# One 512-column load for the pool input weights, a second token block in two halves, and an earlier sample part

### What is the reference?

```python
hn = rmsnorm(x, g_mix)
z = hn @ w_in            # columns: u 512 | b 512 | c 512 | h 512 | gate_pool 1024 | gate_conv 1024
# pooling mixer: trailing windows 2/4/8/16 over four groups of 128 channels
d = window_mean(u) - u
pool = einsum('btgc,gcd->btgd', d, w_group) * scale
# gated short convolution, 3 taps, depthwise
v = c * h
conv = b * sum(w_conv[k] * v_ext[:, k:k + T] for k in range(3))
merged = sigmoid(gp) * (pool @ w_pool_up) + sigmoid(gc) * (conv @ w_conv_out)
x = x + merged @ w_o
# then a dense SwiGLU FFN and a gated per-layer embedding, each behind an rmsnorm
```

### Which lines change?

The two pool-input pieces of 256 columns become one of 512. Block 0 runs the first half of u for all four groups in a row, with tiles 2 and 3 normalised in between. The second block of 512 tokens becomes two blocks of 256, so there are six blocks; the next tiles' normalisation steps are listed for each block. The load of x tile 4 waits for the h piece as before, that of tile 5 no longer names it, and that of tile 6 waits for the b piece. The first sample channel group is issued right behind the last prompt block, and the other three one token block earlier than before; the sample rows' transposes are queued six ticks ahead instead of two or three. The load of the pool's second weight moves from behind block 0's u to the start of the third block. The 72 warming matmuls become 48 and 16, on either side of two small transposes.

```diff
-    WP = [(0, 256), (256, 512), (1024, 1536), (1536, 2048), (512, 1024)]
+    WP = [(0, 512), (1024, 1536), (1536, 2048), (512, 1024)]
...
-    wp_load(2); wp_load(3); wp_load(4)
-    NWARM = 72
+    wp_load(1); wp_load(2); wp_load(3)
+    warm(48)
...
+    warm(16)
...
-                x_load(t + NX1, [Rwp[3]] if t + NX1 < 6 else [])
+                x_load(t + NX1, [Rwp[3]] if t + NX1 == 6 else [])
...
-        if kind == "u":
-            return Rwp[0] if cc < 2 else Rwp[1]
-        return Rwp[{"c": 2, "h": 3, "b": 4}[kind]]
+        return Rwp["uchb".index(kind)]
+
+    BLK = [(0, 512), (512, 256), (768, 256), (1024, 512), (1536, 512), (2048, 128)]
+    LB = len(BLK) - 1
...
-            later.append([3, lambda: u_rows(g, 1)])
+            later.append([6, lambda: u_rows(g, 1)])
...
-        if sb == 4:
-            later.append([2, lambda: v_rows(cc, 1)])
+        if sb == LB:
+            later.append([6, lambda: v_rows(cc, 1)])
...
-    x_load(4, [Rwp[3]])
+    x_load(4, [Rwp[2]])
     n_step("a", 0)
     n_step("b", 0, "dve")
-    consts()
     n_step("a", 1)
     n_step("b", 1, "dve")
+    consts()
     n_step("c", 0); n_step("c", 1)
-    for g in range(2):
+    for g in range(4):
         g_u(g, 0, 0, 256, False)
-    for t in (2, 3):
-        n_step("a", t)
-    for t in (2, 3):
-        n_step("b", t, "dve")
-    for g in range(2, 4):
-        g_u(g, 0, 0, 256, False)
-    for t in (2, 3):
-        n_step("c", t)
+        if g == 0:
+            n_step("a", 2)
+            n_step("b", 2, "dve")
+        if g == 1:
+            n_step("a", 3)
+            n_step("b", 3, "dve")
+    n_step("c", 2); n_step("c", 3)
...
+    NS = {0: [{9: "a0", 10: "b0", 11: "a1", 12: "b1", 13: "c0", 14: "c1"}, 4],
+          1: [{1: "a0", 2: "b0", 4: "a1", 5: "b1", 7: "c0", 9: "c1"}, 6],
+          2: [{0: "a0", 1: "b0", 3: "a1", 4: "b1 c0", 6: "a2", 7: "b2 c1", 9: "a3", 10: "b3 c2", 13: "c3"}, 8],
+          3: [{0: "a0", 1: "b0", 3: "a1", 4: "b1 c0", 6: "a2", 7: "b2 c1", 9: "a3", 10: "b3 c2", 13: "c3"}, 12],
+          4: [{0: "a0", 1: "b0", 4: "c0"}, 16]}
...
-    for sb in range(4):
+    for sb in range(LB):
         run_sb(sb)
-    while later:
-        tick()
+
+    def last_blk(cc):
+        for k_ in "uchb":
+            do(k_, cc, LB)
+    last_blk(0)
...
-        if tb < 4:
-            for k_ in "uchb":
-                do(k_, tb, 4)
-        if tb == 3:
+        if tb < 3:
+            last_blk(tb + 1)
+        elif tb == 3:
             while later:
                 tick()
```

More of the change, by code:

```diff
@@ L363, in build_nc @@
     Rctm = Res(); Rctv = Res()
-    Rwp = [Res() for _ in range(5)]; Dwp = [em.newsem("dwp%d" % i) for i in range(5)]
+    Rwp = [Res() for _ in range(4)]; Dwp = [em.newsem("dwp%d" % i) for i in range(4)]
     Rwup = Res(); Dwup = em.newsem("dwup")
@@ L460, in build_nc @@
     mk_ident(identf, Ridentf)
-    wp_load(1)
     Rexp = Res()
@@ L464, in build_nc, with warm @@
     em.op("pool", "memset", dict(ap=epsc, constant=EPS), writes=[Rexp])
-    em.op("act", "activation", dict(out=hdbuf[:, 2:3], in_=epsc, func=AF.Square), reads=[Rexp], writes=[Res()])
-    wp_load(2); wp_load(3); wp_load(4)
-    NWARM = 72
-    for i in range(NWARM):
-        em.op("pe", "matmul", dict(out=psum[:, 6, 0:128], lhsT=ident[:, :], rhs=ident[:, :], start=True, stop=True),
-              reads=[Rident], writes=[Rps[6]], sig=(i == NWARM - 1))
+    em.op("act", "activation", dict(out=hdbuf[:, 2:3], in_=ident[:, 0:1], func=AF.Square), reads=[Rident], writes=[Res()])
+    wp_load(1); wp_load(2); wp_load(3)
+    def warm(n):
+        for i in range(n):
+            em.op("pe", "matmul", dict(out=psum[:, 6, 0:128], lhsT=ident[:, :], rhs=ident[:, :], start=True, stop=True),
+                  reads=[Rident], writes=[Rps[6]], sig=(i == n - 1))
+    warm(48)
     bq = 7
@@ L646, in gmm @@
         return b
+    us_t = lambda i: tbuf[i][:, 0:368].rearrange("p (s r) -> p s r", r=23)
     def tree(g, sb):
[L649 to L654, removed]
+        nb_ = BLK[sb][1]
+        if sb == LB:
+            n = 23
+            U = us(g); tv = [us_t(0), us_t(1)]; W = sj(wbuf[:, g, 0:128])
+            part = lambda ap, a, b: ap[:, :, a:b]
+        else:
+            n = 15 + nb_
+            U = ubuf[:, g, 0:n]; tv = [tbuf[0][:, 0:n], tbuf[1][:, 0:n]]; W = wbuf[:, g, 0:nb_]
+            part = lambda ap, a, b: ap[:, a:b]
         srcs = [(U, Ru[g]), (tv[0], Rt[0]), (tv[1], Rt[1]), (tv[0], Rt[0])]
@@ L663, in tree @@
             else:
-                dst, rdst = cut_(srcs[lvl + 1][0], lo, n), srcs[lvl + 1][1]
-            em.op("pool", "tensor_tensor", dict(out=dst, in0=cut_(src, lo, n), in1=cut_(src, lo - sh, n - sh), op=ALU.add),
+                dst, rdst = part(srcs[lvl + 1][0], lo, n), srcs[lvl + 1][1]
+            em.op("pool", "tensor_tensor", dict(out=dst, in0=part(src, lo, n), in1=part(src, lo - sh, n - sh), op=ALU.add),
                   reads=[rsrc], writes=[rdst])
             sh *= 2
-    us_t = lambda i: tbuf[i][:, 0:368].rearrange("p (s r) -> p s r", r=23)
     def dop(g, sb):
-        if sb == 4:
+        c0, n = BLK[sb]
+        tb = tb_of(c0 // 128)
+        if sb == LB:
             o_ = sj(pool_out[:, g, SEQ:NTOK]); w_ = sj(wbuf[:, g, 0:128]); u_ = us(g)[:, :, 15:23]
         else:
-            o_ = pool_out[:, g, sb * 512:sb * 512 + 512]; w_ = wbuf[:, g, :]; u_ = ubuf[:, g, 15:527]
+            o_ = pool_out[:, g, c0:c0 + n]; w_ = wbuf[:, g, 0:n]; u_ = ubuf[:, g, 15:15 + n]
         em.op("dve", "scalar_tensor_tensor", dict(out=o_, in0=w_, scalar=1.0 / wins[g], in1=u_, op0=ALU.mult, op1=ALU.subtract),
-              reads=[Rwn[g], Ru[g]], writes=[Rpo[g][sb]])
+              reads=[Rwn[g], Ru[g]], writes=[Rpo[g][tb]])
         if sb == 0:
@@ L698, in v_rows, with g_u @@
               reads=[Rps[b]], writes=[Rvst])
[L700 to L703, removed]
+    def g_u(g, sb, o0=0, n=None, last=True):
+        c0 = BLK[sb][0] + o0
+        n = n or BLK[sb][1]
+        if sb == LB:
             b = nb()
@@ L712, in g_u @@
         elif sb > 0:
-            em.op("act", "activation", dict(out=ubuf[:, g, 0:15], in_=ubuf[:, g, 512:527], func=AF.Copy),
+            em.op("act", "activation", dict(out=ubuf[:, g, 0:15], in_=ubuf[:, g, BLK[sb - 1][1]:BLK[sb - 1][1] + 15], func=AF.Copy),
                   reads=[Ru[g]], writes=[Ru[g]])
         b = gmm("u", g, c0, n)
-        if sb == 4:
+        if sb == LB:
             em.op("act", "activation", dict(out=us(g)[:, :, 15:23], in_=sj(psum[:, b, 0:128]), func=AF.Copy),
@@ L727, in g_u @@
             later.append([6 if sb == 0 else 3, lambda: dop(g, sb)])
-            if sb == 3:
+            if sb == LB - 1:
                 later.append([4, lambda: u_rows(g, 0)])
     def g_c(cc, sb):
-        n = NB[sb]
-        if sb == 4:
+        c0, n = BLK[sb]
+        if sb == LB:
             b = nb()
@@ L740, in g_c @@
         elif sb > 0:
-            em.op("act", "activation", dict(out=vbuf[:, cc, 0:2], in_=vbuf[:, cc, 512:514], func=AF.Copy),
+            em.op("act", "activation", dict(out=vbuf[:, cc, 0:2], in_=vbuf[:, cc, BLK[sb - 1][1]:BLK[sb - 1][1] + 2], func=AF.Copy),
                   reads=[Rv[cc]], writes=[Rv[cc]])
-        b = gmm("c", cc, CB[sb], n)
+        b = gmm("c", cc, c0, n)
         em.op("act", "activation", dict(out=csb[:, cc, 0:n], in_=psum[:, b, 0:n], func=AF.Copy),
@@ L747, in g_h @@
     def g_h(cc, sb):
-        n = NB[sb]
-        b = gmm("h", cc, CB[sb], n)
-        if sb == 4:
+        c0, n = BLK[sb]
+        b = gmm("h", cc, c0, n)
+        if sb == LB:
             vo = vs(cc)[:, :, 2:10]; hi = sj(psum[:, b, 0:128]); ci = sj(csb[:, cc, 0:128])
@@ L753, in g_h @@
         else:
-            vo = vbuf[:, cc, 2:514]; hi = psum[:, b, :]; ci = csb[:, cc, :]
-            v0 = vbuf[:, cc, 0:512]; v1 = vbuf[:, cc, 1:513]; v2 = vbuf[:, cc, 2:514]
+            vo = vbuf[:, cc, 2:2 + n]; hi = psum[:, b, 0:n]; ci = csb[:, cc, 0:n]
+            v0 = vbuf[:, cc, 0:n]; v1 = vbuf[:, cc, 1:1 + n]; v2 = vbuf[:, cc, 2:2 + n]
         em.op("dve", "tensor_tensor", dict(out=vo, in0=hi, in1=ci, op=ALU.mult), reads=[Rps[b], Rcs[cc]], writes=[Rv[cc]])
@@ L767, in g_h @@
         later.append([1, taps])
-        if sb == 4:
-            later.append([2, lambda: v_rows(cc, 1)])
-        elif sb == 3:
+        if sb == LB:
+            later.append([6, lambda: v_rows(cc, 1)])
+        elif sb == LB - 1:
             later.append([3, lambda: v_rows(cc, 0)])
     def g_b(cc, sb):
-        n = NB[sb]
-        b = gmm("b", cc, CB[sb], n)
+        c0, n = BLK[sb]
+        b = gmm("b", cc, c0, n)
         tick()
-        em.op("dve", "tensor_tensor", dict(out=conv_out[:, cc, CB[sb]:CB[sb] + n], in0=psum[:, b, 0:n], in1=csb[:, cc, 0:n], op=ALU.mult),
-              reads=[Rps[b], Rcs[cc]], writes=[Rco[cc][sb]])
+        em.op("dve", "tensor_tensor", dict(out=conv_out[:, cc, c0:c0 + n], in0=psum[:, b, 0:n], in1=csb[:, cc, 0:n], op=ALU.mult),
```

(29 more changed lines are left out.)

### Where does the old version spend its time?

The page is one execution under the profiler, slowest core; times in us unless marked ns, Lnnn a source line. Parts: engine busy times, 40 slices in busy tenths (PEclk is TensorE's granted clock), DMA queues, the critical chain, the costliest instruction groups (busy, mean ns, idle before and its releaser), DMA issues.

```text
span 1011.0 us, 15567 instructions; the slowest of 8 cores (1003.6 to 1011.0 us)
## 1 busy us (share of the span) xinstructions
PE 962.4 (95%) x5308; PEld 476.3 (47%) x5308; DVE 463.6 (46%) x613; ACT 275.8 (27%) x549; POOL 246.1 (24%) x281
## 2 busy tenths in 40 slices
PE   4879999899999999899999999999999999999995
PEld 3435445544444455444444444444444444445442
DVE  2456564322222258823626324512632452276886
ACT  2256754322222233321010111011011001155443
POOL 3403344334333310001010011010301410066332
PEclk8889999999999999999999999999999999999998
DMA  9953033038422374525044226033942600000433
GB/s 152 206 133 106 1 38 37 7 44 119 44 27 27 32 167 136 136 22 56 18 42 64 20 23 84 1 34 31 144 64 23 83 1 1 1 1 6 121 128 125
DMA packets 89084, 63.31 MB, mean 63 GB/s; under 512 B 68279, under 2 KB 76127, under 8 KB 88992
## 3 DMA queue, kind: packets, MB, share of 16 engines
q0 software_dynamic: 80064, 33.63, 28.1%
q1 hardware_dynamic: 8192, 28.15, 8.2%
q10 hardware_dynamic: 752, 0.55, 0.2%
HBM read 86.66 MB, written 9.50 MB: 95 GB/s over the span
## 4 chain that ended last, share of the span: by engine, by line
PE 90%; DMA 2%; POOL 2%; issue 2%; DVE 2%; ACT 1%; DVEq 0%; POOLq 0%; ACTq 0%
PE psum L90 90%; DMA t<-w_in 2%; DVE t L90 2%; POOL t L90 2%; ACT t L90 1%; DVEq L140 0%; POOL t L118 0%; DVEq L101 0%; POOLq L140 0%; ACT L90 0%; POOLq L101 0%; ACTq L101 0%; POOLq L167 0%
## 5 line engine op out<-in xcount | busy, mean ns | idle before, releaser
L90 PE MATMUL psum<-t,t 128*128 128x512 bf16 (+3 forms) x5236 | 956.9, 346 | 34.0 <-DMA t<-w_in 11.2
L90 PEld LDWEIGHTS psum<-t,t 128*128 128x128 bf16 (+1 forms) x5236 | 470.9, 99 | 519.6 <-issue 46.4
L90 DVE TENSOR_TENSOR t<-psum,t 128x1024 f32<-128x1024 f32 (+5 forms) x401 | 346.9, 869 | 463.3 <-PE psum L90 427.2
L90 ACT ACTIVATE t<-psum 128x512 f32<-128x512 f32 (+5 forms) x288 | 152.0, 532 | 617.3 <-PE psum L90 615.0
L90 POOL TENSOR_TENSOR t<-t,t 128x1 f32<-128x1 f32 (+4 forms) x93 | 110.7, 1195 | 237.2 <-DVE t L90 191.9
L118 POOL DMA_DIRECT2D t<-w_ffn_in x44 | 38.8, 889 | 334.2 <-PE psum L90 334.1
L90 ACT ACTIVATE t<-t 128x1024 bf16<-128x1024 f32 (+5 forms) x149 | 87.6, 592 | 64.9 <-DVE t L90 60.1
L90 POOL TENSOR_TENSOR t<-t 128x512 f32<-128x512 f32 (+8 forms) x51 | 49.9, 979 | 103.3 <-ACT t L90 95.8
L90 DVE SCALAR_TENSOR_TENSOR t<-t,t,t 128x512 f32<-128x512 f32 (+2 forms) x58 | 48.7, 841 | 14.3 <-POOL t L90 7.0
L90 ACT ACTIVATE t<-t,t 128x512 f32<-128x512 f32 (+2 forms) x33 | 27.6, 848 | 31.5 <-DVE t L90 31.5
L90 DVE TENSOR_TENSOR t<-t,t 128x1024 f32<-128x1024 f32 (+3 forms) x26 | 24.4, 939 | 3.1 <-DVE t L90 0.5
(11 more groups left out here) (13 smaller groups left out, 16.7 us busy)
## 6 DMA issues: line engine op xcount, KB each, us to landing
t<-xp SPq DMA_DIRECT2D x32, 512.0 KB, 4.4
t<-w_ffn_in POOLq DMA_DIRECT2D x44, 256.0 KB, 5.2
yp<-t SPq DMA_DIRECT2D x16, 512.0 KB, 2.6
t<-w_in POOLq DMA_DIRECT2D x16, 256.0 KB, 5.5
t<-w_ffn_out POOLq DMA_DIRECT2D x4, 1024.0 KB, 10.1
t<-w_in POOLq DMA_DIRECT2D x3, 1024.0 KB, 34.4
t<-w_o POOLq DMA_DIRECT2D x1, 2048.0 KB, 16.1
t<-w_ple_gate POOLq DMA_DIRECT2D x1, 2048.0 KB, 23.8
```

Source lines behind the costliest of these rows:

```text
L90: fn = (lambda eng, meth=meth, kw=kw: getattr(eng, meth)(**kw))
```

### How long did it take before?

| | |
|---|---|
| time, median of 3 runs | 1013.21 us (1011.0 to 1013.86) |
| profiled execution, its own time | 1012.55 us |
| its span (slowest core, 7) | 1011.0 us; cores 1003.6 to 1011.0 us |
| granted TensorE clock, by core | 0.979 to 0.984 |
| TensorE busy | 962.4 us, 95% |
| VectorE busy | 463.6 us, 46% |
| ScalarE busy | 275.8 us, 27% |
| GpSimd busy | 246.1 us, 24% |
| chain of waits | TensorE 90%, DMA 2%, GpSimd 2%, issue 2%, VectorE 2%, ScalarE 1% |

### Faster or slower?

Change in run time: -0.29%.

The changed kernel took 1009.61 us (median), the kernel before 1012.81 us in the runs beside it: a ratio of 0.9971, 95% interval 0.9961 to 0.9981. That is 3 us faster. The forecast was 996 us, faster by 17.

A forecast was written before the change was run, and what follows sets the result against it. TensorE, busy 95% of the span, was taken to bound the kernel. From 1013.2 us, 12 us for the start and 5 us for the sample part were subtracted: 996 us, range 989 to 1005.

The forecast's parts named there:

- The start: Start up to the second block: 14 us earlier, less 2 us for fixed work of the half blocks, net 12 us.
- way to slower: Piece lands near 33.5 us, half blocks stall by 12 us, sample part gains nothing: 1021 us; chance of slower 0.05.
- Landing of the one weight piece: Start: the single 512-column piece lands between 20 us and 27 us, put at 24 us.
- End of block 0 near 57 us: Block 0: from 24 us, pool products 7 us, c, h and b groups 21, transposes 2, lower clock 3.
- 14 us: Second block: its first half follows at once near 57 us, against 70.77 us before.
- The extra fixed work of the two half blocks on ScalarE and VectorE: Half blocks: more fixed work on ScalarE, already 7.50 of 10 us, and on VectorE, charged at 2 us.
- The 70.77 us: Kernel before: start of the first full-size products of the second block, from which the start's gain was counted.
- Sample part, 5 us net: Sample tokens: waits on ScalarE and VectorE go, about 5 us, plus 1 us of clock, less 1 us uncovered group.
- uncovered first sample group: Sample part: placing the first sample group without cover may cost 1 us.
- 1 us more from a clock that no longer falls: Sample part: 1 us gained on top of the waits because the clock no longer falls.

### Why was the prediction wrong?

**Main cause.** The gain of 3 us is the sample part's (its groups issued earlier, its rows' transposes queued further ahead). Put alone into the kernel before, it made it 0.9962 of its time (0.9946 to 0.9978); the change without it stood at 1.0007 (0.9998 to 1.0017). The start, which was to bring 12 us, brought nothing, because the second block in two halves gave its lead back: its latest start over the cores came 8.7 us earlier (70.8 to 62.1 us), it took 38.7 us instead of 31.7 us on average, and at the third block a lead of 1.0 us was left (102.3 to 101.3 us). The prediction had named a stall of the half blocks, of 12 us, in its way to slower, beside a late weight piece and a sample part without gain, and gave slower a chance of 0.05.

**Landing of the one weight piece: right, and better than assumed.** It was put at 24 us; the first products of u started at 20.3 to 21.8 us on the eight cores.

**End of block 0 near 57 us: 5 us too early.** The half block started at 61.4 us on average, though the weights came 3 us sooner than assumed. The sum counted products, transposes and clock, and no waits. Between the b groups at the end of block 0 stand the transposes of x tiles 4 and 5, and on the slowest core TensorE waits 2.02 us and 2.89 us for them. They wait for ScalarE, whose scaling of the second of these tiles started at 56.70 us, right behind the tile's reciprocal on VectorE (56.45 us), which came behind two taps: a hand-over of the same kind as in the half blocks. So the earlier start was worth 8.7 us on the latest core, not 14 us.

**The extra fixed work of the two half blocks on ScalarE and VectorE, charged at 2 us: the step that failed.** It was 7 us, of which 5.4 us is TensorE standing idle; about 1 us of the rest is the transposes of two more tiles. The mechanism was named, its size was guessed from ScalarE's busy share instead of being worked out. Halving the tokens halved TensorE's time for a product group (eight products took 1.73 us with 512 columns and 0.87 us with 256), but not the others' for theirs: a tap on VectorE went from 750 to 543 ns, its scaling on ScalarE from 722 to 502 ns, a copy of 15 columns stayed at 199 ns. Groups of instructions by form in that stretch (count, busy time, mean ns of one, idle before, releaser), the kernel before:

```profile
L90 DVE SCALAR_TENSOR_TENSOR t<-t,t,t 128x512 f32<-128x512 f32 x6 | 4.5, 750 | 1.0 <-ACT t L90 0.7
...
L90 ACT ACTIVATE t<-t,t 128x512 f32<-128x512 f32 x4 | 2.9, 722 | 5.3 <-DVE t L90 5.3
```

and the changed kernel:

```profile
L90 DVE SCALAR_TENSOR_TENSOR t<-t,t,t 128x256 f32<-128x256 f32 x14 | 7.6, 543 | 4.1 <-ACT t L90 3.3
...
L90 ACT ACTIVATE t<-t,t 128x256 f32<-128x256 f32 x7 | 3.5, 502 | 6.7 <-DVE t L90 6.7
```

Each of the two engines waits for the other in front of just these instructions (3.3 and 6.7 us). And the half blocks took two more tiles to normalise (six instead of four), which the undivided block had got done before it began; comparing the start of a block that needs two tiles with the start of one that needs four counts that work as saved. Against 33.5 us of TensorE's work, VectorE then has 24.0 us and ScalarE 25.5 us to do (16.1 and 18.9 us before), in one line of hand-overs. Leaving out only the taps' work in the half blocks (the scaling on ScalarE and the two multiply-adds on VectorE, none of TensorE's) cut them from 38.7 to 34.0 us, TensorE's idle time from 5.4 to 2.2 us, and the kernel from 0.9971 to 0.9925 of the time before. Leaving the block undivided took its time back to 31.3 us with no idle time, and the kernel to 0.9954.

The Trainium skill, "VectorE: DVE Perf Modes", section "The TRN2 errata — SBUF-src ops pay a fixed extra latency per instruction", says that operations of VectorE and ScalarE on SBUF pay a fixed cost per instruction, and advises tiles of 512 elements or more. The trace agrees: with half the columns the tap kept 72% of its time (543 of 750 ns) and the scaling 70% (502 of 722 ns), where a cost in proportion to the columns would have left half.

**Busy time alone does not explain it; the order is argued.** Neither engine was full: ScalarE worked 25.5 of 38.4 us, and stood idle 6.7 us in front of its tap scalings for VectorE's results. Moving half of the crowded normalisation into the first half block changed nothing (0.9972, idle 5.7 us). In front of the longest wait, 2.58 us, a reciprocal of a normalisation started 1.0 us after its input was there, behind two taps and a product; that much of the wait is the order of VectorE's work. No run changed the order and left the work as it was, so how much of the 5.4 us order accounts for is not shown. That transfers were late is excluded: inside the half blocks no engine's idle time ended with a DMA, on any core. The waits view of the changed kernel, 62 to 100.5 us (released by: us in total, times, longest):

```profile
PE psum L90 <- ACT t L90: 3.2, 3, 2.6
PE psum L90 <- DVE t L90: 1.7, 2, 1.4
```

**The slowest core.** The 70.77 us that the sum started from was the latest of eight cores (63.7 to 70.8 us); the others had less to gain. In the changed kernel all cores start the second block within 1.4 us, and the mean core reaches the third block 1.7 us later than before.

**Sample part, 5 us net: held, within the interval.** Alone it measured 3.8 us (1 - 0.9962, of 1012.7 us; the interval reaches from 2.2 to 5.5 us). In the trace it is 2.3 us up to the second column chunk: the waits of 0.9 us went, and new ones came, 1.74 us in the uncovered first sample group and 0.79 and 0.92 us in the second, where 1 us had been charged. The "1 us more from a clock that no longer falls" came as 1.5 us: the second column chunk took 23.6 us at a granted clock of 0.93 to 0.95 (all eight cores before) and takes 22.1 us at 1.00 (all eight cores, in the changed kernel and with the sample part alone). Together that is 3.8 us, as means over the cores. The long stretch behind varies from core to core: from the second column chunk to the end it is 806.7 to 811.0 us in the changed kernel.

**What stays open.** How much of the idle time VectorE and ScalarE cause each, what order alone costs, and whether the single piece with an undivided block beats the sample part alone: 0.9954 (0.9938 to 0.9969) against 0.9962 (0.9946 to 0.9978) does not tell. On the mean core it reaches the third block only 1.0 us before the kernel before (97.4 against 98.4 us), so even the undivided block leaves little of the 12 us.

### What carries over to other kernels?

Cutting a block in half doubles the instructions that the other engines run once per block and group. Before doing it, add up those engines' work per half block at the durations of half-width instructions, with the work that moves into the block because it now starts earlier, and treat the sum as a chain if one engine's result is the next one's input. An earlier start is worth only what is left of it at the next common point: measure there, on the core that comes last, not at the start itself.

### What did the hardware show?

One weight piece for u evened the cores. With two pieces of 256 columns the products of the second piece could begin at 20.2 to 27.1 us by core, and at 21.7 to 26.5 us when the changed kernel got its two pieces back; with one piece of 512 all products of u could begin at 20.3 to 21.8 us (19.8 to 23.7 us over the other kernels with the single piece). For the last weight piece there is no such clear difference: it landed 37.8 to 43.7 us after its issue by core before, 36.0 to 39.9 us in the changed kernel, and 38.6 to 42.1 us in that with the undivided block.

In the stretch from 80 to 100 us of the changed kernel six cores show a granted clock of 0.91 and two show 1.00, with waits at the same places. Windows view, core 0 and core 4:

```profile
core 0: us, PE busy (x) PEld busy (x) DVE busy (x) ACT busy (x) POOL busy (x), PEclk, DMA share, GB/s
80.00:100.00 20.00, 15.73 (x142) 13.12 (x139) 13.21 (x27) 15.40 (x39) 6.83 (x11) 0.91 0.82 175
...
core 4: us, PE busy (x) PEld busy (x) DVE busy (x) ACT busy (x) POOL busy (x), PEclk, DMA share, GB/s
80.00:100.00 20.00, 14.10 (x142) 12.15 (x141) 12.50 (x27) 15.98 (x40) 6.78 (x11) 1.00 0.74 169
```

The same 142 products kept TensorE busy for 15.73 us on core 0 and for 14.10 us on core 4, yet core 4 was no sooner through: its half blocks took 39.5 us, those of core 0 38.4 us. It only stood idle longer (6.8 us against 4.9 us). The run of 68 products behind the wait of 2.58 us shows it: on core 0 it took 8.40 us and the next wait 0.25 us, on core 4 6.75 us and 1.89 us, and from this run's start to the next run's it is 8.65 us on both. Here a faster TensorE bought nothing, because the others set the pace, which is the same finding as that of the taps from the other side.
